# Weight-ring phases of a two-layer transformer kernel: the first tiles of a phase wait for the tile four back, and the two branches are merged tile by tile

## The chip, the cores and the metric

One core of one Trainium2 chip runs the whole program in one launch. The metric is device microseconds of that core, as the median of several executions. Smaller is better.

## The reference

Two layers run one after the other on 512 tokens of width 1024, all in float32. The first is a hybrid layer (neighbourhood attention beside a gated linear recurrence) with a gated convolutional feed-forward. The second is a layer with windowed attention beside a recurrent branch, a merge of the two branches, a squared-ReLU feed-forward and a gated per-layer embedding. The parts that the change touches are these:

```python
# first layer, feed-forward (D_FF = 2816)
a = rmsnorm(h, norm_ffn_pre) @ w_ffn_in
a = sum(ap[:, j:j + L] * conv_w[j] for j in range(CONV_W)) + conv_b
val, gate = a[..., :D_FF], a[..., D_FF:]
y = (jax.nn.gelu(gate, approximate=True) * val) @ w_ffn_out
return h + rmsnorm(y, norm_ffn_post)
...
# second layer, merge and feed-forward (D_FF_2 = 4096)
merged = gates[..., 0, :] * (attn @ w_up_attn[i]) + gates[..., 1, :] * (rw @ w_up_rwkv[i])
x = x + merged @ w_out[i]
hf = rms_norm(x, norm_ffn[i])
x = x + jnp.square(jax.nn.relu(hf @ w_ff1[i])) @ w_ff2[i]
hp = rms_norm(x, norm_ple[i])
x = x + (p[i] @ w_ple[i]) * jax.nn.sigmoid(hp @ w_ple_gate[i])
```

## The kernel before

**The ring.** All large products go through a ring of two weight buffers (`Ring`). A slot is 1 MB of weights. SP loads it (L205), ScalarE writes a rounded copy `w_hi` (L215 in `hi_slot`), and VectorE writes the remainder `w_lo` (L228 in `lo_slot`), which counts the semaphore `split`. TensorE then multiplies three times for each row block (`three_pass`, L240 to L242: hi by hi, lo by hi, hi by lo). Feature rows lie on the partitions and tokens run along the free dimension, so an output tile is 128 features by 512 tokens, or two halves of 258 tokens in the first feed-forward.

**Phases and tiles.** A `Phase` is one product: `count` slots of `tiles` output tiles each. `c0` is the number of tiles of all phases ahead of it, so tile `t` of a phase is number `c0 + t` of the ring. There are four PSUM places for tiles (`outs`, `whole`); tile after tile takes them in turn, so a tile's place was last used four tiles earlier. TensorE counts `tile_done` at the end of a tile. VectorE or ScalarE reads the tile out and counts `tile_free`. `gemm_slot` (L262) holds TensorE's waits:

```python
    pe.wait_ge(R.split, 2 * q + r + 1)
...
        if past(j, (len(outs) + ph.tiles - 1) // ph.tiles) or (isinstance(t, int) and t >= len(outs)):
            pe.wait_ge(R.tile_free, ph.c0 + t - len(outs) + 1)
        elif m == 0 and isinstance(j, int) and j == 0 and ph.c0:
            pe.wait_ge(R.tile_free, ph.c0)
```

From its fifth tile on, a phase waits for the tile four back. The first tile of a phase waits until every tile of the phase ahead has been read out (L274), and its tiles 2 to 4 don't wait. With `ready`, the first tile also waits before each row block for the operand rows that the other engines are still making.

**First feed-forward** (`ffn_block`, tiles named `f_...`, ring `w_...`). Six phases alternate: into[0] (9 slots), out[0] (4), into[1] (8), out[1] (4), into[2] (5), out[2] (4). VectorE reads an `into` tile out at L1508 (`f_a<-f_bank`), convolves it (L1510, L1513), multiplies by the gelu (L1519) and writes the remainder of the hidden row (L1523, which counts `y_done`); ScalarE helps at L1433 to L1443. Tiles of out[0] are read out by ScalarE (L1448 in `first_sum`), those of out[1] and out[2] by VectorE (L1534 in `more_sum`). The first slot of out[2] is `paired_slot` (L1384): all row blocks but the last of both tiles, and then the last ones.

**Second layer's end** (`merge_block`, tiles named `g_...`). Phases: `up` (4 slots of 4 tiles), `out` (4 of 2), four pairs `ff1[g]`, `ff2[g]` (4 of 2 each), `ple` (1 of 8), `pgate` (4 of 2). In `up`, ScalarE applies the sigmoid to a gate tile (L2949, counts `gate_open`), and VectorE multiplies the product by it (L3025, counts `tile_free`). Tiles 0 to 7 are the first branch, 8 to 15 the second. In slots 2 and 3, after the four multiplications, VectorE adds the branches of four tiles (L3029, counts `both`), ScalarE copies each sum to `u_hi` (L2953, counts `m_hi`), and VectorE writes the four remainders `u_lo` (L3032, counts `m_done`). The phase `out` starts row block k of its first tile when `m_done` has reached k + 1. Read-outs are at L3005 (`out`, `ff2`), L3050 (`ff1`), L3066 (`ple`) and L3077 (`pgate`). Here each slot's `hi_next` and `lo_next` split the next slot's weights at the head of a slot, in the queues of ScalarE and VectorE. All engines run their queues in the order in which the code is written; the loops of four slots are unrolled.

Of the kernel before, what the change touches and what calls it, by code (L numbers as in the profile page):

```python
# [14 lines left out]
F32 = mybir.dt.float32  # L15
F32R = mybir.dt.float32r
U8 = mybir.dt.uint8
ALU = mybir.AluOpType
# [5 lines left out]
KT = D // P  # L24
# [234 lines left out]
    lo_slot(dve, nc, R, q + 1, r)  # L259


def gemm_slot(pe, nc, R, ph, j, q, r, u_hi, u_lo, outs, rows=range(KT), cols=SLOT, ready=None, then=None):  # L262

    pe.wait_ge(R.split, 2 * q + r + 1)
    for m in range(ph.tiles):
        place = (r * ph.tiles + m) % len(outs)
        t = ph.tiles * j + m  # L270
        if past(j, (len(outs) + ph.tiles - 1) // ph.tiles) or (isinstance(t, int) and t >= len(outs)):
            pe.wait_ge(R.tile_free, ph.c0 + t - len(outs) + 1)
        elif m == 0 and isinstance(j, int) and j == 0 and ph.c0:
            pe.wait_ge(R.tile_free, ph.c0)  # L274
        for part, (out, tok) in enumerate(outs[place]):
            for k, row in enumerate(rows):
                if ready and part == 0 and isinstance(t, int) and t == 0:
                    pe.wait_ge(ready[0], ready[1] + k + 1)
                at = k * cols + m * P
                last = three_pass(nc, out, R.hi[:, r, at:at + P], R.lo[:, r, at:at + P],  # L280
                                  u_hi[:, row, tok], u_lo[:, row, tok], k == 0, k == len(rows) - 1)
        last.then_inc(R.tile_done, 1)
        if then:
            then(m)
# [1001 lines left out]
def ffn_block(nc, io, C, PV, h, rms, block, R, into, out, groups, u_hi, u_lo, acc, before):  # L1286

    with ExitStack() as ctx:
# [49 lines left out]
        @block.tensor  # L1338
        def _(pe):
            pe.wait_ge(wo_added, KT - 1)  # L1340
            sum_tokens(pe, nc, C, bank[:, 4, :], wo_sum, T, TG, True, False)
            pe.wait_ge(wo_squared, KT)
            sum_tokens(pe, nc, C, bank[:, 4, :], wo_sq[:, (KT - 1) % 2, :], T, TG, False, True).then_inc(tok_sum, 1)
            pe.wait_ge(tok_diag, 1)
            spread_tokens(pe, nc, C, [bank[:, 0, :], bank[:, 1, :]], diag, T, TG).then_inc(row_done, 1)

            def first_slot(j, q, r):

                pe.wait_ge(R.split, 2 * q + r + 1)
                for k in range(KT):  # L1350
                    pe.wait_ge(u_done, k + 1)
                    for m in range(2):
                        at = k * SLOT + m * P
                        for half, tok in outs[2 * r + m]:
                            last = three_pass(nc, half, R.hi[:, r, at:at + P], R.lo[:, r, at:at + P],
                                              u_hi[:, k, tok], u_lo[:, k, tok], k == 0, k == KT - 1)
                        if k == KT - 1:
                            last.then_inc(R.tile_done, 1)
                    pe.wait_ge(h_squared, k + 1)
                    sum_tokens(pe, nc, C, bank[:, 3, :], h_sq[:, k % 2, :], T, TG, k == 0, k == KT - 1).then_inc(h_summed, 1)  # L1360

            def second_slot(j, q, r):

                pe.wait_ge(R.split, 2 * q + r + 1)
                pe.wait_ge(scaled, KT)
                for m in range(2):
                    for half, tok in outs[2 * r + m]:
                        for k in range(KT):
                            at = k * SLOT + m * P
                            last = three_pass(nc, half, R.hi[:, r, at:at + P], R.lo[:, r, at:at + P],  # L1370
                                              u_hi[:, k, tok], u_lo[:, k, tok], k == 0, k == KT - 1)
                    last.then_inc(R.tile_done, 1)
                    if m == 0:
                        pe.wait_ge(tok_diag, 2)
                        spread_tokens(pe, nc, C, [bank[:, 2, :], bank[:, 3, :]], diag, T, TG).then_inc(row_done, 1)
                        pe.wait_ge(row_read, 1)

            def into_slot(g, j, q, r):
                if g == 0 and isinstance(j, int) and j < 2:
                    (first_slot, second_slot)[j](j, q, r)  # L1380
                else:
                    gemm_slot(pe, nc, R, into[g], j, q, r, u_hi, u_lo, outs)

            def paired_slot(ph, q, r, rows, first):  # L1384

                pe.wait_ge(R.split, 2 * q + r + 1)
                pe.wait_ge(R.tile_free, ph.c0)
                for ks in (range(len(rows) - 1), [len(rows) - 1]):
                    for m in range(2):
                        out = whole[(r * 2 + m) % len(whole)][0][0]  # L1390
                        for k in ks:
                            pe.wait_ge(y_done, first + k + 1)
                            at = k * SLOT + m * P
                            last = three_pass(nc, out, R.hi[:, r, at:at + P], R.lo[:, r, at:at + P],
                                              y_hi[:, rows[k], :], y_lo[:, rows[k], :], k == 0, k == len(rows) - 1)
                        if k == len(rows) - 1:
                            last.then_inc(R.tile_done, 1)

            def out_slot(g, j, q, r):
                if g == 2 and isinstance(j, int) and j == 0:  # L1400
                    paired_slot(out[g], q, r, places[g], 8 * g)
                else:
                    gemm_slot(pe, nc, R, out[g], j, q, r, y_hi, y_lo, whole, places[g], ready=(y_done, 8 * g))

            for g, (t0, count) in enumerate(groups):
                each_slot(pe, into[g], lambda j, q, r, g=g: into_slot(g, j, q, r))
                each_slot(pe, out[g], lambda j, q, r, g=g: out_slot(g, j, q, r))

        @block.scalar
        def _(act):  # L1410
# [32 lines left out]
                nc.scalar.activation(y_hi[:, bass.ds(place, 1), :].rearrange("p o n -> p (o n)"), c[:, r, 0, 2:NEAR], ACT.Copy).then_inc(y_hi_done, 1)  # L1443

            def first_sum(j, q, r):
                for m in range(2):
                    act.wait_ge(R.tile_done, out[0].c0 + 2 * j + m + 1)
                    nc.scalar.activation(sum_x[:, bass.ds(2 * j + m, 1), :].rearrange("p o n -> p (o n)"), bank[:, 2 * (2 * r + m), :],  # L1448
                                         ACT.Copy).then_inc(R.tile_free, 1)
                hi_ahead(act, nc, R, out[0], j, q, r)  # L1450
# [19 lines left out]
        def _(dve):  # L1470
# [31 lines left out]

            def hidden(ph, t0, j, q, r):
                t = t0 + j
                for m in range(2):
                    dve.wait_ge(R.tile_done, ph.c0 + 2 * j + m + 1)
                    src = bank[:, 2 * (2 * r + m):2 * (2 * r + m) + 2, 1:part + 1]
# [1279 lines left out]
def merge_block(nc, io, C, PV, h, attn_t, rw_t, gate_pre):  # L2787

    with ExitStack() as ctx:
# [80 lines left out]
        def _(pe):  # L2870
# [9 lines left out]
                pe.wait_ge(tok_diag, n)  # L2880
                spread_tokens(pe, nc, C, [bank[:, 5, :]], diag, P, NB).then_inc(row_done, 1)

            def products(ph, hi, lo, rows=range(KT), cols=SLOT, ready=None, then=None):
                each_slot(pe, ph, lambda j, q, r: gemm_slot(pe, nc, R, ph, j, q, r, hi, lo, outs, rows, cols, ready,
                                                            then and (lambda m: then(j, m))))

            def after_first(j, m):
                if j == 0:
# [16 lines left out]
                products(ff2[g], u_hi, u_lo, ready=(relu_done, KT * g))  # L2905
            pe.wait_ge(p_done, 1)
            products(ple, p_hi, p_lo, range(2), D, then=after_ple)
            products(pgate, y_hi, y_lo, ready=(u_done, KT), then=after_gate)

        @block.scalar  # L2910
        def _(act):
# [33 lines left out]
            def up_slot(j, q, r):  # L2945
                hi_next(act, nc, R, up, j, q, r)
                act.wait_ge(gate_loaded[j], 16)
                for t in range(4 * j, 4 * j + 4):
                    nc.scalar.activation(branch[:, t, :], branch[:, t, :], ACT.Sigmoid).then_inc(gate_open, 1)  # L2949
                if j >= 2:  # L2950
                    for t in range(4 * (j - 2), 4 * (j - 2) + 4):
                        act.wait_ge(both, t + 1)
                        nc.scalar.activation(u_hi[:, t, :], branch[:, t, :], ACT.Copy).then_inc(m_hi, 1)  # L2953

            each_slot(act, up, up_slot)
            act.wait_ge(p_loaded, 16)
# [29 lines left out]
        def _(dve):  # L2986
# [32 lines left out]
            def up_slot(j, q, r):  # L3019
                lo_next(dve, nc, R, up, j, q, r)  # L3020
                for m in range(4):
# [1 line left out]
                    dve.wait_ge(R.tile_done, up.c0 + t + 1)  # L3023
                    dve.wait_ge(gate_open, t + 1)
                    nc.vector.tensor_tensor(branch[:, t, :], bank[:, m, :], branch[:, t, :], ALU.mult).then_inc(R.tile_free, 1)  # L3025
                if j >= 2:
                    for t in range(4 * (j - 2), 4 * (j - 2) + 4):
                        dve.wait_ge(R.tile_free, up.c0 + KT + t + 1)
                        nc.vector.tensor_tensor(branch[:, t, :], branch[:, t, :], branch[:, KT + t, :], ALU.add).then_inc(both, 1)  # L3029
                    for t in range(4 * (j - 2), 4 * (j - 2) + 4):  # L3030
                        dve.wait_ge(m_hi, t + 1)
                        nc.vector.tensor_tensor(u_lo[:, t, :], branch[:, t, :], u_hi[:, t, :].bitcast(F32), ALU.subtract).then_inc(m_done, 1)  # L3032

            each_slot(dve, up, up_slot)
            dve.wait_ge(p_hi_done, 1)
# [194 lines left out]
```

## Time and profile before

| | us |
|---|---|
| median of 3 runs | 1904.34 |
| lowest and highest | 1903.39, 1904.81 |
| span of the profiled execution | 1902.2 |
| around the span, against the median | 2.1 |
| TensorE matmuls busy | 1761.9 (93% of the span) |
| VectorE busy | 1020.4 (54%) |
| ScalarE busy | 650.3 (34%) |
| GpSimd busy | 88.4 (5%) |

The span runs from the first to the last instruction of one profiled execution. The device time holds some 2 us more, and a time of the profiled execution itself is not given apart from its span. The first feed-forward takes the stretch from about 440 to 804 us, and `merge_block` that from about 1377 us to the end. Busy time of matmuls counts a pipelined matmul's whole modelled length, so a gap between two matmuls is read from their starts.

### The profile page before, as it was taken

The numbers are of one execution on the slowest core, as the hardware profiler recorded it, in microseconds if no ns is written. First come the engines' busy times: TensorE is split into PE (matmuls) and PEld (weight loads), VectorE is DVE, ScalarE is ACT, GpSimd is POOL, SyncE is SP. The second block draws the span as 40 slices with busy tenths as digits, with TensorE's granted clock in tenths as the row PEclk, the third lists the DMA queues.
The fourth block names the chain that finished last, engine by engine and source line by source line (L and its number), as shares of the span: only waits on it lengthen the run. The fifth ranks groups of instructions, "written<-read, shape, count | busy, mean of one in ns | idle before, by whom it ended". The sixth has DMA issues, their size and how long they took to land. (4 is left out here: it accounts for less than half of the span.)

```text
span 1902.2 us, 38594 instructions
## 1 busy us (share of the span) xinstructions
PE 1761.9 (93%) x17168; PEld 1517.4 (80%) x17168; DVE 1020.4 (54%) x1527; ACT 650.3 (34%) x1067; POOL 88.4 (5%) x115
## 2 busy tenths in 40 slices
PE   6998999889999999999999988887589999999998
PEld 5888877889979979897777777777468887888877
DVE  3235675555735636557664455654656535353554
ACT  3243244533433423433333333332244312121232
POOL 7000000010000000100000000000002000000020
PEclk8999999989999999979999999999889999999999
DMA  5211120211222222312222100000052222222221
GB/s 165 89 68 45 56 89 23 90 45 67 89 103 92 94 89 89 111 64 88 78 95 73 56 14 4 5 4 9 4 230 89 92 107 89 91 97 100 89 89 67
DMA packets 29132, 144.57 MB, mean 76 GB/s; under 512 B 6315, under 2 KB 9659, under 8 KB 14380
## 3 DMA queue, kind: packets, MB, share of 16 engines
q1 hardware_dynamic: 24828, 133.58, 19.7%
q0 software_dynamic: 3856, 7.87, 1.5%
q8 instruction: 132, 2.16, 0.5%
q10 hardware_dynamic: 288, 0.73, 0.1%
q14 instruction: 28, 0.23, 0.0%
HBM read 134.82 MB, written 8.91 MB: 76 GB/s over the span
## 5 line engine op out<-in xcount | busy, mean ns | idle before, releaser
L228 DVE TENSOR_TENSOR w_w_lo<-w_w_raw,w_w_hi 128x2048 fp32r<-128x2048 f32 x66 | 151.2, 2292 | 182.5 <-ACT w_w_hi L215 182.1
L240 PE MATMUL f_bank<-u_hi,w_w_hi 128*128 128x258 f32 x704 | 202.5, 288 | 6.7 <-DVE u_lo L1481 4.2
L241 PE MATMUL f_bank<-u_hi,w_w_lo 128*128 128x258 f32 x704 | 201.3, 286 | 0.0
L242 PE MATMUL f_bank<-u_lo,w_w_hi 128*128 128x258 f32 x704 | 199.9, 284 | 0.0
L240 PE MATMUL g_bank<-g_y_hi,g_w_hi 128*128 128x512 f32 x384 | 151.2, 394 | 17.0 <-DVE g_w_lo L228 12.7
L241 PE MATMUL g_bank<-g_y_hi,g_w_lo 128*128 128x512 f32 x384 | 150.2, 391 | 0.0
L242 PE MATMUL g_bank<-g_y_lo,g_w_hi 128*128 128x512 f32 x384 | 150.2, 391 | 0.0
L215 ACT ACTIVATE g_w_hi<-g_w_raw 128x2048 fp32r<-128x2048 f32 x45 | 85.9, 1909 | 167.7 <-PE g_bank L242 165.5
L240 PEld LDWEIGHTS f_bank<-u_hi,w_w_hi 128*128 128x128 f32 x704 | 134.2, 191 | 8.0 <-issue 7.2
L215 ACT ACTIVATE w_w_hi<-w_w_raw 128x2048 fp32r<-128x2048 f32 x66 | 125.8, 1906 | 32.0 <-PE f_bank L242 32.0
L242 PEld LDWEIGHTS f_bank<-u_lo,w_w_hi 128*128 128x128 f32 x704 | 135.0, 192 | 0.0
L228 DVE TENSOR_TENSOR g_w_lo<-g_w_raw,g_w_hi 128x2048 fp32r<-128x2048 f32 x45 | 108.3, 2408 | 48.9 <-ACT g_w_hi L215 48.8
L241 PEld LDWEIGHTS f_bank<-u_hi,w_w_lo 128*128 128x128 f32 x704 | 134.5, 191 | 0.0
L240 PE MATMUL g_bank<-g_u_hi,g_w_hi 128*128 128x512 f32 x320 | 125.1, 391 | 4.2 <-issue 4.2
L242 PE MATMUL g_bank<-g_u_lo,g_w_hi 128*128 128x512 f32 x320 | 124.5, 389 | 0.0
L241 PE MATMUL g_bank<-g_u_hi,g_w_lo 128*128 128x512 f32 x320 | 124.5, 389 | 0.0
L1716 PE MATMUL a_bank<-u_hi,w_w_hi 128*128 128x512 f32 x240 | 98.3, 409 | 2.3 <-DVE shift L2034 1.6
L240 PEld LDWEIGHTS g_bank<-g_y_hi,g_w_hi 128*128 128x128 f32 x384 | 72.6, 189 | 34.3 <-issue 19.7
L1718 PE MATMUL a_bank<-u_hi,w_w_lo 128*128 128x512 f32 x240 | 98.0, 408 | 0.0
L1720 PE MATMUL a_bank<-u_lo,w_w_hi 128*128 128x512 f32 x240 | 98.0, 408 | 0.0
L242 PEld LDWEIGHTS g_bank<-g_y_lo,g_w_hi 128*128 128x128 f32 x384 | 72.6, 189 | 15.4
L241 PEld LDWEIGHTS g_bank<-g_y_hi,g_w_lo 128*128 128x128 f32 x384 | 72.7, 189 | 15.0
(516 smaller groups left out, 3948.7 us busy)
## 6 DMA issues: line engine op xcount, KB each, us to landing
g_w_raw<-in_w_ff SPq DMA_DIRECT2D x32, 1024.0 KB, 4.8
w_w_raw<-in_w_in SPq DMA_DIRECT2D x30, 1024.0 KB, 4.8
w_w_raw<-in_w_ffn_in SPq DMA_DIRECT2D x22, 1024.0 KB, 4.8
w_w_raw<-in_w_ffn_out SPq DMA_DIRECT2D x12, 1024.0 KB, 4.8
w_w_raw<-in_w_o SPq DMA_DIRECT2D x4, 1024.0 KB, 5.0
gate_pre<-rw_t POOLq DMA_DIRECT2D x16, 256.0 KB, 2.3
g_w_raw<-in_w_up SPq DMA_DIRECT2D x4, 1024.0 KB, 9.0
g_branch<-gate_pre SPq DMA_DIRECT2D x4, 1024.0 KB, 12.3
```

The source lines that it names most:

```text
L215: nc.scalar.activation(R.hi[:, r, 0:size], R.raw[:, r, 0:size], ACT.Copy).then_inc(R.hi_done, 1)
L228: nc.vector.tensor_tensor(R.lo[:, r, 0:size], R.raw[:, r, 0:size], R.hi[:, r, 0:size].bitcast(F32), ALU.subtract).then_inc(R.split, 1)
L240: nc.tensor.matmul(out, w_hi, u_hi, start=start, stop=False)
L241: nc.tensor.matmul(out, w_lo, u_hi, start=False, stop=False)
L242: return nc.tensor.matmul(out, w_hi, u_lo, start=False, stop=stop)
L1716: nc.tensor.matmul(tile_bank(g), w_hi, u_hi[:, k, :], start=k == 0, stop=False)
L1718: nc.tensor.matmul(tile_bank(g), w_lo, u_hi[:, k, :], start=False, stop=False)
L1720: last = nc.tensor.matmul(tile_bank(g), w_hi, u_lo[:, k, :], start=False, stop=k == KT - 1)
```

## The change

Tiles 1 to 4 of every phase that `gemm_slot` runs now wait for the tile four places back; `pgate` passes `back=2`, since its first place (it starts in an odd slot) was last used by the tile two back. `paired_slot` waits for two tiles fewer. Two waits are added that keep the order in which `tile_free` is counted by two engines. In `up`, the sigmoid, the sum's copy, the multiplication, the sum and the remainder of a tile now follow each other tile by tile in slots 2 and 3. Lines after L262 have moved by a few numbers: before and after stand L2949 and L2951 (sigmoid), L2953 and L2954 (copy), L3025 and L3026 (multiplication), L3032 and L3037 (remainder).

```diff
-def gemm_slot(pe, nc, R, ph, j, q, r, u_hi, u_lo, outs, rows=range(KT), cols=SLOT, ready=None, then=None):
+def gemm_slot(pe, nc, R, ph, j, q, r, u_hi, u_lo, outs, rows=range(KT), cols=SLOT, ready=None, then=None, back=None):
...
-        elif m == 0 and isinstance(j, int) and j == 0 and ph.c0:
-            pe.wait_ge(R.tile_free, ph.c0)
+        elif ph.c0:
+            pe.wait_ge(R.tile_free, ph.c0 + t - (back or len(outs)) + 1)
...
                 pe.wait_ge(R.split, 2 * q + r + 1)
-                pe.wait_ge(R.tile_free, ph.c0)
+                pe.wait_ge(R.tile_free, ph.c0 + 2 - len(whole))
...
             def first_sum(j, q, r):
+                if isinstance(j, int) and j == 0:
+                    act.wait_ge(R.tile_free, out[0].c0)
...
                 t = t0 + j
+                if ph is into[1] and isinstance(j, int) and j == 0:
+                    dve.wait_ge(R.tile_free, ph.c0)
...
-            products(pgate, y_hi, y_lo, ready=(u_done, KT), then=after_gate)
+            products(pgate, y_hi, y_lo, ready=(u_done, KT), then=after_gate, back=2)
...
                 for t in range(4 * j, 4 * j + 4):
                     nc.scalar.activation(branch[:, t, :], branch[:, t, :], ACT.Sigmoid).then_inc(gate_open, 1)
-                if j >= 2:
-                    for t in range(4 * (j - 2), 4 * (j - 2) + 4):
-                        act.wait_ge(both, t + 1)
-                        nc.scalar.activation(u_hi[:, t, :], branch[:, t, :], ACT.Copy).then_inc(m_hi, 1)
+                    if j >= 2:
+                        act.wait_ge(both, t - KT + 1)
+                        nc.scalar.activation(u_hi[:, t - KT, :], branch[:, t - KT, :], ACT.Copy).then_inc(m_hi, 1)
...
                     nc.vector.tensor_tensor(branch[:, t, :], bank[:, m, :], branch[:, t, :], ALU.mult).then_inc(R.tile_free, 1)
-                if j >= 2:
-                    for t in range(4 * (j - 2), 4 * (j - 2) + 4):
-                        dve.wait_ge(R.tile_free, up.c0 + KT + t + 1)
-                        nc.vector.tensor_tensor(branch[:, t, :], branch[:, t, :], branch[:, KT + t, :], ALU.add).then_inc(both, 1)
-                    for t in range(4 * (j - 2), 4 * (j - 2) + 4):
-                        dve.wait_ge(m_hi, t + 1)
-                        nc.vector.tensor_tensor(u_lo[:, t, :], branch[:, t, :], u_hi[:, t, :].bitcast(F32), ALU.subtract).then_inc(m_done, 1)
+                    if j >= 2:
+                        dve.wait_ge(R.tile_free, up.c0 + t + 1)
+                        nc.vector.tensor_tensor(branch[:, t - KT, :], branch[:, t - KT, :], branch[:, t, :], ALU.add).then_inc(both, 1)
+                        if t > KT:
+                            merged_low(t - KT - 1)
+                if j == 3:
+                    merged_low(KT - 1)
+
+            def merged_low(t):
+                dve.wait_ge(m_hi, t + 1)
+                nc.vector.tensor_tensor(u_lo[:, t, :], branch[:, t, :], u_hi[:, t, :].bitcast(F32), ALU.subtract).then_inc(m_done, 1)
```

What the merge's rewriting does to two queues, for slot 3 of `up` (the last four tiles) and the two instructions behind it. First ScalarE's queue, before (`g_w_hi` is the weight copy of the next slot, `g_branch` the sigmoid, `g_u_hi` the copy of the sum, `g_p_hi` a small operand of a later phase):

```order
L215 ACTIVATE g_w_hi<-g_w_raw 128x2048
L2949 ACTIVATE g_branch<-g_branch 128x512 x4
L2953 ACTIVATE g_u_hi<-g_branch 128x512 x4
L2957 ACTIVATE g_p_hi<-g_p_raw 128x1024
L215 ACTIVATE g_w_hi<-g_w_raw 128x2048 x2
```

and now:

```order
L215 ACTIVATE g_w_hi<-g_w_raw 128x2048
L2951 ACTIVATE g_branch<-g_branch 128x512
L2954 ACTIVATE g_u_hi<-g_branch 128x512
L2951 ACTIVATE g_branch<-g_branch 128x512
L2954 ACTIVATE g_u_hi<-g_branch 128x512
L2951 ACTIVATE g_branch<-g_branch 128x512
L2954 ACTIVATE g_u_hi<-g_branch 128x512
L2951 ACTIVATE g_branch<-g_branch 128x512
L2954 ACTIVATE g_u_hi<-g_branch 128x512
L2958 ACTIVATE g_p_hi<-g_p_raw 128x1024
```

The sigmoid of a tile now stands behind the copy of the tile before it; before, all four sigmoids stood ahead of the first copy. VectorE's queue for the same slot, before (`g_w_lo` is the weight remainder, L3025 the multiplication, L3029 the sum, L3032 the remainder):

```order
L228 TENSOR_TENSOR g_w_lo<-g_w_raw,g_w_hi 128x2048
L3025 TENSOR_TENSOR g_branch<-g_bank,g_branch 128x512 x4
L3029 TENSOR_TENSOR g_branch<-g_branch 128x512 x4
L3032 TENSOR_TENSOR g_u_lo<-g_branch,g_u_hi 128x512 x4
L3036 TENSOR_TENSOR g_p_lo<-g_p_raw,g_p_hi 128x1024
```

and now:

```order
L228 TENSOR_TENSOR g_w_lo<-g_w_raw,g_w_hi 128x2048
L3026 TENSOR_TENSOR g_branch<-g_bank,g_branch 128x512
L3029 TENSOR_TENSOR g_branch<-g_branch 128x512
L3037 TENSOR_TENSOR g_u_lo<-g_branch,g_u_hi 128x512
L3026 TENSOR_TENSOR g_branch<-g_bank,g_branch 128x512
L3029 TENSOR_TENSOR g_branch<-g_branch 128x512
L3037 TENSOR_TENSOR g_u_lo<-g_branch,g_u_hi 128x512
L3026 TENSOR_TENSOR g_branch<-g_bank,g_branch 128x512
L3029 TENSOR_TENSOR g_branch<-g_branch 128x512
L3037 TENSOR_TENSOR g_u_lo<-g_branch,g_u_hi 128x512
L3026 TENSOR_TENSOR g_branch<-g_bank,g_branch 128x512
L3029 TENSOR_TENSOR g_branch<-g_branch 128x512
```

Two remainders (L3037) follow the last sum. The remainder behind a tile's sum is that of the tile before it.

## Rows read from the trace of the kernel before

**Rows 1.** Waits of PE, 500 to 780 us: us in total, times, longest us.
```profile
PE f_bank L240 <- issue: 4.5, 3, 2.8
PE f_bank L240 <- DVE acc L1534: 0.9, 1, 0.9
PE f_bank L240 <- ACT acc L1448: 0.8, 1, 0.8
```

**Rows 2.** Waits of PE, 1430 us to the end.
```profile
PE g_bank L240 <- issue: 5.8, 7, 0.8
PE g_bank L240 <- DVE h L3005: 3.5, 4, 0.9
```

**Rows 3.** Timeline, ff1[1] to ff2[1]: start, length us, instruction, idle before and releaser.
```profile
1613.97 0.39 PE L242 MATMUL g_bank<-g_y_lo,g_w_hi 128*128 128x512 f32 x1
1614.40 0.69 DVE L3050 SCALAR_TENSOR_TENSOR g_branch<-g_bank,g_rows 128x512 f32<-128x512 f32 x1 [3.29 <-PE g_bank L242]
...
1615.19 0.47 PE L240 MATMUL g_bank<-g_u_hi,g_w_hi 128*128 128x512 f32 x1 [0.83 <-issue]
...
1615.50 0.39 PE L241 MATMUL g_bank<-g_u_hi,g_w_lo 128*128 128x512 f32 x1
```

**Rows 4.** Timeline of PE inside ff2[0]: the second row is a tile's start, with waits.
```profile
1558.45 0.39 PE L242 MATMUL g_bank<-g_u_lo,g_w_hi 128*128 128x512 f32 x1
1558.67 0.39 PE L240 MATMUL g_bank<-g_u_hi,g_w_hi 128*128 128x512 f32 x1
```

**Rows 5.** Timeline, into[0] to out[0], PE and then DVE.
```profile
526.36 0.28 PE L242 MATMUL f_bank<-u_lo,w_w_hi 128*128 128x258 f32 x1
529.47 0.47 PE L240 MATMUL f_bank<-f_y_hi,w_w_hi 128*128 128x512 f32 x1 [2.83 <-issue]
...
525.04 0.69 DVE L1523 TENSOR_TENSOR f_y_lo<-f_c,f_y_hi 128x512 fp32r<-128x512 f32 x1 [0.70 <-ACT f_y_hi L1443]
...
528.68 0.68 DVE L1508 TENSOR_TENSOR f_a<-f_bank,rms 128x514 f32<-128x514 f32 x1
```

**Rows 6.** Timeline, second slot of out[2]: its weight remainder, its first matmul.
```profile
775.97 2.29 DVE L228 TENSOR_TENSOR w_w_lo<-w_w_raw,w_w_hi 128x2048 fp32r<-128x2048 f32 x1
...
779.11 0.39 PE L240 MATMUL f_bank<-f_y_hi,w_w_hi 128*128 128x512 f32 x1
```

**Rows 7.** Timeline, pgate: read-out of its first tile, first matmul of its third.
```profile
1863.58 0.68 DVE L3077 TENSOR_TENSOR g_branch<-g_bank,g_rows 128x512 f32<-128x512 f32 x1
...
1864.13 0.39 PE L240 MATMUL g_bank<-g_y_hi,g_w_hi 128*128 128x512 f32 x1
```

**Rows 8.** Timeline of DVE in the last two slots of up.
```profile
1415.29 0.68 DVE L3025 TENSOR_TENSOR g_branch<-g_bank,g_branch 128x512 f32<-128x512 f32 x1
...
1433.43 2.49 DVE L3029 TENSOR_TENSOR g_branch<-g_branch 128x512 f32<-128x512 f32 x4
1435.84 2.49 DVE L3032 TENSOR_TENSOR g_u_lo<-g_branch,g_u_hi 128x512 fp32r<-128x512 f32 x4
```

**Rows 9.** Timeline of ACT there, and its sigmoids as a group (busy us, mean ns, idle).
```profile
1425.61 1.90 ACT L215 ACTIVATE g_w_hi<-g_w_raw 128x2048 fp32r<-128x2048 f32 x1
...
1434.15 2.44 ACT L2953 ACTIVATE g_u_hi<-g_branch 128x512 fp32r<-128x512 f32 x4 [4.55 <-DVE g_branch L3029]
1436.49 1.04 ACT L2957 ACTIVATE g_p_hi<-g_p_raw 128x1024 fp32r<-128x1024 f32 x1
...
L2949 ACT ACTIVATE g_branch<-g_branch 128x512 f32<-128x512 f32 x16 | 8.7, 616 | 0.0
```

**Rows 10.** Timeline of PE, up to out: up's last matmul, row block 4, second tile.
```profile
1432.40 0.39 PE L242 MATMUL g_bank<-g_y_lo,g_w_hi 128*128 128x512 f32 x1
...
1436.58 0.50 PE L240 MATMUL g_bank<-g_u_hi,g_w_hi 128*128 128x512 f32 x1
...
1439.44 0.39 PE L240 MATMUL g_bank<-g_u_hi,g_w_hi 128*128 128x512 f32 x1
```

**Rows 11.** Stretch around the longest of these gaps: length, busy us (PE, PEld, DVE, ACT, POOL), clock, DMA.
```profile
526.00:530.00 4.00, 1.17 (x8) 0.92 (x7) 2.44 (x4) 1.42 (x2) 0.00 (x0) 1.00 0.46 195
```

More of the change, by code:

```diff
@@ L2881, in spread, with products @@
                 spread_tokens(pe, nc, C, [bank[:, 5, :]], diag, P, NB).then_inc(row_done, 1)
-            def products(ph, hi, lo, rows=range(KT), cols=SLOT, ready=None, then=None):
+            def products(ph, hi, lo, rows=range(KT), cols=SLOT, ready=None, then=None, back=None):
                 each_slot(pe, ph, lambda j, q, r: gemm_slot(pe, nc, R, ph, j, q, r, hi, lo, outs, rows, cols, ready,
-                                                            then and (lambda m: then(j, m))))
+                                                            then and (lambda m: then(j, m)), back))
             def after_first(j, m):
```

## The prediction, before the changed kernel ran

> **What bounds the kernel now.** The table ahead has TensorE's matmuls busy for 93% of the span, so I looked first for the moments at which TensorE waits. The view of waits, taken for TensorE alone over the first feed-forward and over the second layer's end, answers that at once: 5 waits there [rows 1] and 11 here [rows 2]. That is one per change of phase, and all stand at L240, the first matmul of a tile. The view puts most of them down to "issue", so the releaser has to be read from the timeline. There [rows 3] the last matmul of ff1[1] starts at 1613.97, VectorE's read-out of that last tile runs from 1614.40 to 1615.09, and the next matmul starts at 1615.19, a hop of 0.10 us behind it. This is the wait for all tiles of the phase ahead. The place that the new tile goes to has been free for three tiles.
>
> Each such gap costs more than its printed idle time, since a printed matmul length contains pipelined time. In [rows 3] the starts lie 1.22 us apart, and inside a phase 0.22 to 0.23 [rows 4]: 0.99 us lost. The second matmul follows after 0.31 instead of 0.23: another 0.08. So 1.07 us are lost where 0.83 is printed, 0.24 more per gap, and I take that for all 16.
>
> **The change, part by part.**
>
> *The waits of the first tiles.* The printed gaps add up to 4.5 + 0.9 + 0.8 + 5.8 + 3.5 = 15.5 us [rows 1, 2]. With 16 x 0.24 = 3.8 that makes **19.3 us** if every one closes and nothing is late behind it. What must hold: at a phase's start TensorE now needs the tile four back, freed about three tiles ago, the weights of its slot, and its operand rows. In the phase pairs the weights were split one slot or more earlier. The operand rows of the last tile of ff1 come three VectorE steps behind that tile, while the first tile of ff2 asks for that row as its eighth. A row block is three matmuls, 0.68 us, so that is 7 x 0.68 = 4.8 us after its start.
>
> The longest gap, 2.83 us at into[0] to out[0] [rows 5], is the same wait with VectorE late: TensorE ended at 526.4, but VectorE reached the read-out of the last tile only at 528.68. The last row that out[0] asks for in its first tile is finished at 525.04 + 0.69 = 525.73, before TensorE gets there; the row of the last slot is kept for out[1]. So I count this gap as closed too: 3.1 of the 19.3 us.
>
> *Waits that are added.* Tiles 2 to 4 of a phase now have a wait that they lacked: 3 in each of 15 phases, 2 in out[2] behind its paired slot, 47 in all. A tile start with waits inside a phase, which ran into nothing late, lies 0.22 us behind the matmul ahead [rows 4], as any other. I price a wait that is long met at 0; the restart cost of 0.08 us [rows 3] bounds it from above (3.8 us for all 47), and nothing speaks for a gain. The two waits for the order of counting, in `first_sum` and `hidden`, are met when they come: ScalarE has waited for that same count in the line before, and VectorE's next instruction needs a tile that TensorE starts only then. The Trainium skill, page Perfetto Trace Analysis, section Identifying Dependency Chains, says that an instruction with waits on several engines may get extra semaphore instructions ahead of it; it gives no price, and this trace shows none at such a start.
>
> *What is late next, first place: out[2].* Its second slot starts at 779.11, and the weight remainder for it runs on VectorE from 775.97 to 778.26 [rows 6]. VectorE is held there by the last hidden rows, which hang on the end of into[2] and don't move. TensorE would now come at 779.11 - 1.07 = 778.04 and must stay until 778.26 + 0.10. With the restart that is **0.4 us given back**.
>
> *Second place: pgate.* With `back=2` its third tile waits for the read-out of its first, although its place was freed earlier. That read-out ends at 1863.58 + 0.68 = 1864.26, and the third tile starts at 1864.13 [rows 7]. Both hang on the end of the first tile, so they move together: 0.23 us to the hop's end and 0.08 for the restart, **0.3 us given back**.
>
> *Third place: the merge.* Here the order of the queues works against its aim. ScalarE's sigmoid of tile t + 1 stands behind the copy of the sum of tile t; the copy waits for the sum, the sum for the multiplication, and the multiplication of t + 1 for the sigmoid. So a ring of four steps runs on two engines. A dependent step starts 0.72 us behind the one ahead (sum at 1433.43, copy at 1434.15) [rows 8, 9]; a copy takes 2.34 / 4 = 0.585 to the next instruction, a sigmoid 0.616 [rows 9], plus a hop of 0.04. One turn: 0.72 + 0.72 + 0.585 + 0.616 + 0.04 = **2.68 us**, about the time of a tile of `up` on TensorE, so time lost at the start is not caught up. Before, four multiplications ran back to back.
>
> The first turn starts as before, at 1415.29 [rows 8]. Three turns on, tile 11 is multiplied at 1423.33; its sum's copy starts at 1424.77, the weight copy (1.90 us) [rows 9] behind it at 1425.36, and the weight remainder (2.29 us) [rows 6] ends at about 1429.55, near where it was. Tile 12 is multiplied at 1429.51, tile 15 at 1437.55. The remainders, 0.68 us each, of rows 5, 6 and 7 are then done at 1436.89, 1439.57 and 1440.33. Before, the last one was done at 1435.84 + 2.49 = 1438.33.
>
> TensorE now starts `out` at 1432.63, 0.23 behind the last matmul of `up` [rows 10]. Row block 5 would come 5 x 0.68 later, at 1436.03, and waits until 1436.94; block 6 then waits from 1437.70 until 1439.62; block 7 is just met, and the second tile starts at **1441.1**. Before, it started at 1439.44 [rows 10], and the one stall there, at 1436.58, is 0.05 behind the remainder that this way of counting puts at 1436.53. So this boundary, which is in the 19.3 us with a gain of 1.07, loses 1.7 instead: **2.8 us given back**. The bounds are a full gain (0 given back) and one more turn of delay (5.5).
>
> New waits of 0.9 and 1.9 us inside a tile could cost more than their length by the clock. The row shows that they shouldn't: the stretch with the 2.83 us gap has a granted clock of 1.00, the level of 2.4 GHz [rows 11]. The Trainium skill, page TensorE: Matmul & The Clock Gate, section The HAM clock gate, says that the slow clock is the default and idleness brings it back. By it a fall to 1.2 GHz could follow the stall; with the 6 matmuls of the last two row blocks at twice their 0.23 us the sum would be 1.4 us less. The trace does not agree for a gap of 2.83 us, and I count nothing.
>
> *The sum.* 19.3 - 0.4 - 0.3 - 2.8 = **15.8 us**. Against the profiled execution that is a span of 1902.2 - 15.8 = 1886.4. The median of the runs lies 2.1 us above that span, so the time is 1904.34 - 15.8 = **1888.5 us**, 0.8% less. What follows each stretch hangs on TensorE's last tile and moves along with it.
>
> **The rivals.**
>
> 1. *The merge gains as meant* (chance 0.10). If the turn were well shorter than a tile, the boundary would gain its 1.07: 18.6 us, **1885.7**. For it: the remainders no longer stand in a block of four. Against it: the order of ScalarE's queue and every duration above.
> 2. *The long gap stays* (0.10). Something else, a read-out that ScalarE or VectorE reaches late, would hold out[0] when its first wait is gone: 15.8 - 3.1 = 12.7, **1891.6**. Against it: the rows it needs are there at 525.73.
> 3. *The gain of the first feed-forward is lost again* (0.06), by the stage behind it waiting for work that didn't move: 5 gaps give 6.2 + 5 x 0.24 = 7.4, less 0.4; without them 8.8 are left, **1895.5**. The profile shows no such work.
> 4. *Each added wait costs a restart* (0.04): 3.8 us less gain, **1892.3**.
> 5. *The same mechanism, slower than before* (0.03). If a met wait in TensorE's queue cost more than 15.8 / 47 = 0.34 us, the change would lose. At 0.5 us each it would give 23.5 - 15.8 = 7.7 us more, **1912**. The start at 1558.67 [rows 4] speaks against it.
> 6. *The change does not open the boundaries* (0.03), because another wait ends at the same moment everywhere: **1904.3**. The 0.10 us hop behind the read-out [rows 3] says which wait ended last, but not how long the next one would.
>
> **How the numbers follow.** The forecast has 0.64. Its own range, from the restart costs and half a turn in the merge, is 1887 to 1890.5. From 1884.8 (rival 1 and the spread of the runs, 0.9) to 1893.0 (rivals 2 and 4) the range holds 0.88 by this count; I leave it there, since the merge's bounds reach as far. A measurement can tell about 0.2% (3.8 us) from no change. Faster: forecast and rivals 1 to 4, 0.94. Same: rival 6, 0.03. Slower: rival 5, 0.03.
>
> **What would show it.** Right: TensorE's waits at L240 disappear at 14 of the 16 boundaries; one remains at the second slot of out[2] and one at the third tile of pgate, each under 0.4 us; the first tile of `out` stalls twice, for about 0.9 and 1.9 us, on the merge's remainders, and ScalarE alternates sigmoid and copy about every 2.7 us. Wrong: a gap above 0.5 us at into[0] to out[0], no stall in the first tile of `out`, or small gaps at the starts of tiles 2 to 4.

## The result, and the profile after

| | before | after |
|---|---|---|
| median, us | 1904.57 (4 runs, 1903.39 to 1907.55) | 1892.83 (4 runs, 1886.36 to 1893.22) |
| ratio, 95% interval | | 0.9932, 0.9913 to 0.9951 |
| span of the profiled execution, us | 1902.2 | 1891.2 |
| mean granted clock there | 0.973 | 0.970 |

The change makes the kernel 0.7% faster, clear of 0.2%. The forecast was 1888.5 us in a range of 1884.8 to 1893.0. By the medians 11.7 us went and by the spans 11.0, where the sum said 15.8.

**The boundaries.** TensorE's waits in the profile after have no line between 490 and 790 us, where [rows 1] had five waits, and from 1410 us to the end there is one line, where [rows 2] had eleven (columns: us in total, times, longest us):

```profile
PE g_bank L240 <- DVE g_u_lo L3037: 2.6, 2, 1.7
```

The timeline after, at into[0] to out[0] (first pair, against [rows 5]) and at ff1[1] to ff2[1] (second pair, against [rows 3]); columns are start and length in us, then the instruction:

```profile
528.06 0.28 PE L242 MATMUL f_bank<-u_lo,w_w_hi 128*128 128x258 f32 x1
528.18 0.40 PE L240 MATMUL f_bank<-f_y_hi,w_w_hi 128*128 128x512 f32 x1
...
1610.36 0.39 PE L242 MATMUL g_bank<-g_y_lo,g_w_hi 128*128 128x512 f32 x1
1610.59 0.39 PE L240 MATMUL g_bank<-g_u_hi,g_w_hi 128*128 128x512 f32 x1
```

A phase's first matmul now starts 0.12 or 0.23 us behind the last one of the phase ahead, as inside a phase. Over all 16 boundaries the starts lay 1.11 to 1.26 us apart before, and 3.11 at the long one. Now each is 0.12 or 0.23. Summed over the 16, that is 18.0 us from start to start, and with the restart of the second matmul (0.08 each) 19.3, as in the sum.

**What was given back at out[2] and pgate.** The timeline after at both places (against [rows 6, 7]):

```profile
773.24 0.39 PE L242 MATMUL f_bank<-f_y_lo,w_w_hi 128*128 128x512 f32 x1
773.74 0.50 PE L240 MATMUL f_bank<-f_y_hi,w_w_hi 128*128 128x512 f32 x1
...
1852.48 0.39 PE L242 MATMUL g_bank<-g_y_lo,g_w_hi 128*128 128x512 f32 x1
1852.99 0.47 PE L240 MATMUL g_bank<-g_y_hi,g_w_hi 128*128 128x512 f32 x1
```

Both starts lie 0.50 us apart in place of 0.23: 0.27 each, and with the restart 0.35. They are too short to be printed as waits.

**The merge.** ScalarE's timeline after, in the last slot of `up`, shows the ring (L2954 is the copy of the sum, L2951 the sigmoid of the next tile; in brackets the idle time before, and what ended it). In [rows 9] the four copies were one row:

```profile
1426.12 0.63 ACT L2954 ACTIVATE g_u_hi<-g_branch 128x512 fp32r<-128x512 f32 x1 [3.17 <-DVE g_branch L3029]
1426.66 0.61 ACT L2951 ACTIVATE g_branch<-g_branch 128x512 f32<-128x512 f32 x1
1428.83 0.63 ACT L2954 ACTIVATE g_u_hi<-g_branch 128x512 fp32r<-128x512 f32 x1 [1.55 <-DVE g_branch L3029]
1429.37 0.62 ACT L2951 ACTIVATE g_branch<-g_branch 128x512 f32<-128x512 f32 x1
1431.54 0.63 ACT L2954 ACTIVATE g_u_hi<-g_branch 128x512 fp32r<-128x512 f32 x1 [1.55 <-DVE g_branch L3029]
```

A turn takes 1428.83 - 1426.12 = 2.71 us. VectorE waits in it for each sigmoid, and its remainders come one by one (against [rows 8]):

```profile
1427.38 0.69 DVE L3026 TENSOR_TENSOR g_branch<-g_bank,g_branch 128x512 f32<-128x512 f32 x1 [0.69 <-ACT g_branch L2951]
1430.09 0.69 DVE L3026 TENSOR_TENSOR g_branch<-g_bank,g_branch 128x512 f32<-128x512 f32 x1 [0.69 <-ACT g_branch L2951]
...
1431.42 0.69 DVE L3037 TENSOR_TENSOR g_u_lo<-g_branch,g_u_hi 128x512 fp32r<-128x512 f32 x1
...
1432.79 0.69 DVE L3026 TENSOR_TENSOR g_branch<-g_bank,g_branch 128x512 f32<-128x512 f32 x1 [0.68 <-ACT g_branch L2951]
...
1434.13 1.47 DVE L3037 TENSOR_TENSOR g_u_lo<-g_branch,g_u_hi 128x512 fp32r<-128x512 f32 x2
```

TensorE in the first tile of `out` (against [rows 10]):

```profile
1427.77 0.39 PE L240 MATMUL g_bank<-g_u_hi,g_w_hi 128*128 128x512 f32 x1
...
1432.17 0.50 PE L240 MATMUL g_bank<-g_u_hi,g_w_hi 128*128 128x512 f32 x1 [0.84 <-DVE g_u_lo L3037]
...
1434.87 0.80 PE L240 MATMUL g_bank<-g_u_hi,g_w_hi 128*128 128x512 f32 x1 [1.74 <-DVE g_u_lo L3037]
1435.46 0.63 PE L241 MATMUL g_bank<-g_u_hi,g_w_lo 128*128 128x512 f32 x1
1435.89 0.63 PE L242 MATMUL g_bank<-g_u_lo,g_w_hi 128*128 128x512 f32 x1
...
1437.60 0.63 PE L240 MATMUL g_bank<-g_u_hi,g_w_hi 128*128 128x512 f32 x1
```

Row block 5 waits 0.84 us and block 6 waits 1.74, forecast as 0.9 and 1.9. But behind the second stall the matmuls start 0.43 us apart, not 0.23, into the second tile and up to 1440.98. The stretches after show why (columns: length, busy us of PE, PEld, DVE, ACT, POOL with counts, granted clock, DMA share, GB/s; against [rows 11]):

```profile
1428.00:1434.00 6.00, 4.29 (x18) 2.92 (x16) 4.53 (x8) 2.31 (x4) 0.00 (x0) 1.00 0.15 59
1434.00:1441.00 7.00, 6.13 (x15) 4.80 (x16) 5.62 (x6) 3.38 (x3) 0.00 (x0) 0.51 0.05 6
1441.00:1889.00 448.00, 444.78 (x1985) 368.44 (x1983) 222.91 (x226) 120.41 (x117) 27.47 (x14) 1.00 0.27 94
```

From 1434 to 1441 the granted clock is 0.51: the 1.2 GHz level. On either side it is 1.00. It falls at 1434.1, while TensorE still stands in the second stall, and rises again at 1440.9.

### The profile page after: what moved, and what is told of

The parts are those of the page before. It is cut to its first block and busy times, and to the rows that moved or that the text cites. A ratio compares the mean times of both kernels' runs of the same rounds, so it can differ in the third digit from the quotient of the medians.

```text
span 1891.2 us, 38611 instructions
## 1 busy us (share of the span) xinstructions
PE 1762.4 (93%) x17168; PEld 1521.7 (80%) x17168; DVE 1020.7 (54%) x1527; ACT 650.2 (34%) x1067; POOL 88.5 (5%) x115
```

## The experiments

Two theories were open. **The clock**: the ring makes stalls in `out`, and the stalls bring the slow clock, which costs about as much as the stalls. **Scatter**: the slow stretch at 1434 us is one of the many that every profile of this kernel has in its earlier stages, and is there by chance. The first four kernels below ran on one chip, the next two on a second and the last four on a third; each time the kernel before was timed beside them, at 1901.68 us (17 runs, 1891.33 to 1906.65), 1900.98 us (19 runs, 1894.59 to 1903.53) and 1900.5 us (11 runs, 1893.22 to 1905.04). In all runs one measure leaves the earlier stages out: the time from the first matmul of `out` to the first of ff1[0], where no other boundary lies (before: 1433.62 to 1478.51, 44.89 us, which includes the wait at its end).

### The new waits alone

`gemm_slot`, `paired_slot` and the two ordering waits are those of the change; the merge is the old one.

```diff
-                    if j >= 2:
-                        act.wait_ge(both, t - KT + 1)
-                        nc.scalar.activation(u_hi[:, t - KT, :], branch[:, t - KT, :], ACT.Copy).then_inc(m_hi, 1)
+                if j >= 2:
+                    for t in range(4 * (j - 2), 4 * (j - 2) + 4):
+                        act.wait_ge(both, t + 1)
+                        nc.scalar.activation(u_hi[:, t, :], branch[:, t, :], ACT.Copy).then_inc(m_hi, 1)
...
```

> Only the waits are changed; the merge keeps its old order. The account by stalls: the phase boundaries close (19.3 us), less 0.4 at out[2] and 0.3 at pgate. At up to out nothing is gained, since the remainders come when they came before: the first tile of out starts 1.0 us earlier and stalls once, for about 1.2 us, before row block 4, and its second tile starts where it did. That is 17.5 us less than before, a time of about 1887. If the slow clock at the start of out comes from the two stalls of the new merge order, it is not seen here (granted clock 1.00). Rival: the slow spell belongs to the earlier start of out or to chance; then it is seen here too, and the time is about 1890.

Measured: 1884.51 us, ratio 0.9924 (0.9897 to 0.9951). TensorE's waits from 1415 to 1450 us:

```profile
PE g_bank L240 <- DVE g_u_lo L3034: 1.1, 1, 1.1
```

One stall of 1.1 us is left, the clock stays at 1.00 behind it, and `out` takes 44.91 us against 49.49 in the change. So the old merge order, with the new waits, is the better one at this place: the new one, as the change has it, costs 4.6 us there.

### ScalarE's sigmoids first

The change with one alteration: in a slot, ScalarE does its four sigmoids ahead of its four copies. VectorE keeps the new order.

```diff
-                    if j >= 2:
-                        act.wait_ge(both, t - KT + 1)
+                if j >= 2:
+                    for t in range(4 * j, 4 * j + 4):
+                        act.wait_ge(both, t - KT + 1)
```

> The change, but in slots 2 and 3 of up ScalarE runs the four sigmoids ahead of the four copies; VectorE keeps the order tile by tile. The account by stalls: the ring of four steps is cut, the multiplication of a tile waits for TensorE alone, the last remainder is done some 3 us after the last tile of up, and the first tile of out does not stall. No slow clock there. 18.9 us less than before, a time of about 1885.7, and 2 to 3 us less than the change without a slow spell. Rival, stalls are not the matter and the slow spell is chance: no faster than the change, whose runs lie from 1886.4 to 1893.2.

Measured: 1882.1 us, ratio 0.9915 (0.9884 to 0.9945). No wait is left at `out`, it takes 43.52 us, and the stretch over the boundary has the full clock (columns as above):

```profile
1420.00:1441.00 21.00, 21.00 (x94) 17.40 (x93) 15.92 (x18) 8.84 (x10) 3.48 (x2) 1.00 0.26 94
```

The ring was thus what delayed the merge: cutting the link from copy to sigmoid removes the stalls and the slow stretch together.

### The same, and pgate without its wait

```diff
-        elif ph.c0:
+        elif ph.c0 and t < (back or len(outs)):
```

The third and fourth tiles of `pgate` no longer wait for the tile two back; every other tile waits as in the change.

> As the kernel with the sigmoids first, and the third and fourth tile of pgate have no wait (their places were freed tiles ago, and the second tile waited for a later count). The account: the stall of 0.3 us at the third tile of pgate goes; 19.2 us less than before, about 1885.4. Rival: another wait ends there at the same time, and nothing changes.

Measured: 1882.65 us, ratio 0.9907 (0.9876 to 0.9938). The start of pgate's third tile no longer lags, and from the first matmul of `out` to the end of the span 457.0 us pass instead of 457.4. The gain is too small for the times to show beside the kernel with the sigmoids first.

### The change again, on that chip

> The change itself, again. If the slow clock at the start of out follows from the two stalls, its profile shows the spell of about 7 us there again, and most runs lie near 1893. If it is chance, it is missing in some. The two stalls themselves (0.8 and 1.7 us) must be there in either case, and the slow spells between 1020 and 1350 us differ in number from profile to profile.

Measured: 1883.86 us, ratio 0.9928 (0.9907 to 0.9949). That most runs would lie near 1893 missed: two of the eleven lie above 1891. The slow stretch at the start of `out` is there again, 6.8 us long from 1421 us on, and `out` takes 49.45 us. The times of the four kernels of this chip overlap: the change's eleven runs reach from 1880.12 to 1892.07, those of the kernel with the sigmoids first from 1877.76 to 1886.38.

### The merge alone

The old waits with the new merge order: the diff's parts in `up` alone.

> Only the merge is changed; the waits of first tiles are as before. The account: out now waits for the last read-out of up, which the ring of four steps puts 4.7 us later, so TensorE stands idle for about 5.5 us instead of 0.8 and the second tile of out starts 4.4 us later than before. A slow clock after so long a wait would add up to 3 us more. Slower than before by 4.4 to 7.5 us: 1909 to 1912. Rival, the new merge order is harmless by itself: within 1 us of before.

Measured: 1907.98 us against 1900.98 before, ratio 1.0033 (1.0016 to 1.005): slower, by 7.0 us by the medians, where 4.4 to 7.5 were expected. Without the new waits TensorE waits at the start of `out` for the read-out of all of `up`'s tiles, and the last multiplication is the one that the ring delays (TensorE's waits from 1425 to 1445 us):

```profile
PE g_bank L240 <- issue: 5.7, 1, 5.7
```

The clock is at half again for 6.8 us. It falls at 1432.4, within the stall, so that 4.3 of them lie behind its end at 1434.9. This kernel also has the old wait at into[0] to out[0], the same 2.83 us as in [rows 5], and there its trace reads:

```profile
524.34 0.28 PE L242 MATMUL f_bank<-u_lo,w_w_hi 128*128 128x258 f32 x1
527.45 0.47 PE L240 MATMUL f_bank<-f_y_hi,w_w_hi 128*128 128x512 f32 x1 [2.83 <-issue]
527.75 0.53 PE L241 MATMUL f_bank<-f_y_hi,w_w_lo 128*128 128x512 f32 x1
528.08 0.63 PE L242 MATMUL f_bank<-f_y_lo,w_w_hi 128*128 128x512 f32 x1
528.51 0.63 PE L240 MATMUL f_bank<-f_y_hi,w_w_hi 128*128 128x512 f32 x1
```

The matmuls behind the gap start 0.43 us apart: half the clock, for 3.4 us. It falls only 0.4 us after TensorE has started again, so the row of [rows 11], which ends 0.53 us behind the gap, could hardly show it. The stretches of the merge alone around its gap, and then that of before behind its own (columns as above):

```profile
520.00:528.00 8.00, 5.17 (x41) 4.94 (x40) 5.73 (x7) 2.06 (x3) 0.00 (x0) 0.99 0.36 133
528.00:535.00 7.00, 7.00 (x25) 5.56 (x24) 5.09 (x5) 3.34 (x5) 0.00 (x0) 0.77 0.19 57
...
530.00:800.00 270.00, 266.68 (x1760) 245.78 (x1759) 141.39 (x147) 92.11 (x94) 6.46 (x6) 1.00 0.27 94
```

The kernel before did keep 1.00 behind the gap, as the prediction said, but that was one outcome of two.

### The first feed-forward alone

The new waits in `paired_slot` and in the first layer's phases only; the second layer as before (`back=0` there keeps the old wait).

```diff
+        elif back == 0:
+            if m == 0 and j == 0 and ph.c0:
+                pe.wait_ge(R.tile_free, ph.c0)
         elif ph.c0:
             pe.wait_ge(R.tile_free, ph.c0 + t - (back or len(outs)) + 1)
```

> Only the waits of the first feed-forward are changed; everything behind it is as before. The account: 7.4 less 0.4, so 7.0 us less, a time of about 1897.5, and the shift is there at 780 us and, up to slow spells of the clock, still at 1380 us. Rival, the stage behind gives it back: the shift is 7 us at 780 us and nearly gone at 1380 us, time about 1904.

Measured: 1892.36 us against 1900.98, ratio 0.996 (0.9945 to 0.9975), 8.6 us by the medians. By the traces the kernel lies 7.0 us further ahead at 780 us than at 420 us, and it is still as far ahead at 1026. At 1380 us, which the expectation names, it is 10 us further ahead than at 420, since the slow stretches of the two traces differ between 1100 and 1380. So the gain of the first feed-forward is the size forecast and isn't lost behind it: rival 3 falls.

### The copies one tile later, the two stalls as one, and both earlier kernels again

Four kernels on a third chip. In the first, ScalarE copies the sum of a tile behind the next tile's sigmoid, so that a sigmoid waits for no sum of the tile just ahead:

```diff
-                    if j >= 2:
-                        act.wait_ge(both, t - KT + 1)
-                        nc.scalar.activation(u_hi[:, t - KT, :], branch[:, t - KT, :], ACT.Copy).then_inc(m_hi, 1)
+                    if t > KT:
+                        copy(t - KT - 1)
+                if j == 3:
+                    copy(KT - 1)
```

> ScalarE copies the sum of a tile one sigmoid later, so that no sigmoid waits for a sum. Theory (the ring of sigmoid, multiplication, sum and copy made the stalls in the first tile of out, and these brought the half clock): no stall above 0.3 us there, granted clock 1.00 from 1421 to 1441, and the same time as with the four sigmoids ahead of the four copies, within 3 us; 2 to 6 us less than the change as it was. Rival (the half clock at this place comes from the start of the phase itself, not from the stalls): 6.8 us at 0.51 remain after the start of out and the time is that of the change, within 2 us.

In the second, TensorE takes row block 5 of the first tile of `out` only when row 6 is there too; nothing else of the change is altered:

```diff
-                    pe.wait_ge(ready[0], ready[1] + k + 1)
+                    pe.wait_ge(ready[0], ready[1] + k + 1 + (k in ready[2:]))
...
-            products(out, u_hi, u_lo, ready=(m_done, 0))
+            products(out, u_hi, u_lo, ready=(m_done, 0, KT - 3))
```

> The change with its two stalls put into one: TensorE takes row block 5 of the first tile of out only when row 6 is there too. The stall starts where the first one did and ends where the second one did, about 3.5 us, and the second tile starts 0.68 us later than with two stalls, were the clock full in both. Theory A (a stall of this length brings the half clock, in one piece or two): 5 to 7 us at about 0.5 follow, and the time is that of the change, 0 to 2 us more. Theory B (one gap leaves the clock at 1.00, as the 2.83 us gap of the kernel before did; two gaps close together lower it): clock 1.00 behind the stall, and 1 to 3 us less than the change.

> The four sigmoids of a slot ahead of its four copies, once more, on another chip. Theory: no stall and no half clock at the start of out, 2 to 6 us less than the change. Rival (the difference of the first runs was scatter): the same as the change within 1 us.

> The change itself, beside the three others on one chip. Theory: stalls of about 0.8 and 1.7 us and then 6.8 us at about 0.5 in the first tile of out, as in its two earlier profiles; 11 to 18 us less than the kernel before. Rival: the clock at this place is scatter, and this profile has 1.00 there, with the second tile of out about 3 us earlier.

Measured, against 1900.5 us before:

| kernel | median, us (lowest to highest) | ratio (95% interval) |
|---|---|---|
| copies one tile later | 1878.58 (1878.09 to 1884.58) | 0.9899 (0.9877 to 0.9921) |
| sigmoids first | 1884.27 (1876.62 to 1887.94) | 0.9906 (0.9884 to 0.9928) |
| the change | 1886.66 (1884.66 to 1891.03) | 0.9936 (0.9916 to 0.9956) |
| the change, one stall | 1888.88 (1884.27 to 1891.73) | 0.9936 (0.9916 to 0.9956) |

The one stall is 3.53 us long, and TensorE goes on behind it at the slow clock at once (TensorE's timeline of that kernel):

```profile
1428.03 0.39 PE L242 MATMUL g_bank<-g_u_lo,g_w_hi 128*128 128x512 f32 x1
1431.95 0.80 PE L240 MATMUL g_bank<-g_u_hi,g_w_hi 128*128 128x512 f32 x1 [3.53 <-DVE g_u_lo L3037]
1432.54 0.63 PE L241 MATMUL g_bank<-g_u_hi,g_w_lo 128*128 128x512 f32 x1
1432.97 0.63 PE L242 MATMUL g_bank<-g_u_lo,g_w_hi 128*128 128x512 f32 x1
```

The slow clock lasts 6.8 us, from 1431.1 on, so theory A held: the stall need not come in two pieces. The time is 2.2 us above the change's, just outside the 0 to 2 expected, with equal ratios.

The change's third profile has the same stalls, but the slow clock behind them ends sooner:

```profile
1428.25 0.79 PE L240 MATMUL g_bank<-g_u_hi,g_w_hi 128*128 128x512 f32 x1 [1.73 <-DVE g_u_lo L3037]
1428.84 0.63 PE L241 MATMUL g_bank<-g_u_hi,g_w_lo 128*128 128x512 f32 x1
...
1430.98 0.58 PE L240 MATMUL g_bank<-g_u_hi,g_w_hi 128*128 128x512 f32 x1
1431.39 0.39 PE L241 MATMUL g_bank<-g_u_hi,g_w_lo 128*128 128x512 f32 x1
```

That is 3.4 us in place of 6.8, so the expectation of 6.8 missed in its length. Its time is 13.8 us below that of before, where 11 to 18 were expected; the kernel with the sigmoids first lies 2.4 us below it, where 2 to 6 were.

With the copies one tile later the stretch over the boundary is full again:

```profile
1420.00:1441.00 21.00, 21.00 (x95) 17.38 (x94) 12.15 (x12) 7.57 (x8) 3.49 (x2) 1.00 0.29 100
```

Its median is 8.1 us below the change's, more than the 2 to 6 expected, and 5.7 below the kernel with the sigmoids first, where 3 were allowed. The traces don't bear out a difference between these two. In both, 457.4 us pass from the first matmul of `out` to the end of the span; the kernels differ nowhere ahead of the merge, and what the profiled runs differ in (1419.40 and 1428.73 us to that matmul) lies almost all there.

All traces with the new waits in `out`, sorted by what TensorE does there (us):

| kernel | stalls printed there | half clock there | first matmul of `out` to ff1[0] | to the end of the span |
|---|---|---|---|---|
| sigmoids first (twice), with pgate, copies later | none | none | 43.52 each | 457.4, 457.4, 457.0, 457.4 |
| new waits alone | 1.1 | none | 44.91 | 458.8 |
| the change | 0.84, 1.74 | 6.8 | 49.49 | 463.4 |
| the change again | 0.82, 1.73 | 6.8 | 49.45 | 463.4 |
| the change, third | 0.83, 1.73 | 3.4 | 48.13 | 462.0 |
| the change, one stall | 3.53 | 6.8 | 50.13 | 464.0 |

Scatter is out as the explanation at this place: half clock is there in all five traces with over 2 us of stalls about the start of `out` (the merge alone is the fifth), and in none of the others. In these five it begins 0.3 to 0.9 us ahead of the end of the stall (2.5 in the merge alone).

## Why the prediction was right, and where it was off

**The direction, the places and the gain of the boundaries were right.** The 16 boundaries gave the 19.3 us that were summed, the long gap at into[0] among them, so rival 2 falls. out[2] and pgate took back about 0.35 us each, where 0.4 and 0.3 stood. No small gap appears at the starts of tiles 2 to 4: rivals 4 and 5 fall, and a met wait on TensorE costs nothing that the trace shows. Rival 6 falls with the boundaries, rival 3 with the run of the first feed-forward alone.

**The ring was right.** A turn takes 2.71 us for 2.68 summed, and it lies where the sum put it: the last multiplication starts 5.02 us behind the first matmul of `out` (1432.79 and 1427.77), and 4.92 were forecast (1437.55 and 1432.63). Without the ring `out` takes 43.52 us, and the stalls of the change, start to start, are 1.00 and 1.91 us (1.23 and 2.14 less 0.23). Rival 1 falls for the change, but the kernels with the sigmoids first show that the merge would have gained as meant with another order of ScalarE's queue.

**The term that was mis-sized is "by the clock", which was counted as nothing.** Of the 49.49 - 43.52 = 5.97 us that the change loses in `out`, 2.9 are the stalls. The other 3.1 are slower matmuls: 0.1 behind the first stall, and 3.0 at the half clock behind the second, in 12 steps of 0.43 us in place of 0.23 and one at each end of them (0.59 and 0.40). The prediction took one row, the clock of 1.00 behind a 2.83 us gap, as showing that this wouldn't happen. That row ends 0.53 us behind the gap, and the merge alone shows the same gap with half the clock from 0.4 us behind it. The Trainium skill, page TensorE: Matmul & The Clock Gate, section The HAM clock gate, was the better guide: idleness brings the slow clock back. The traces agree: about the five stalls of over 2 us at the start of `out` the clock fell to half while TensorE stood, for 6.8 us in four of them. The 1.4 us worked out beside it counted the first tile alone, and the traces show 1.36 us there (the second tile starts 9.83 us behind the first, and 8.47 were forecast); the slow clock then ran on into the second tile.

**The rest of the shortfall.** Of the sum 4.8 us didn't come by the spans, and 3.1 of them are this term. About 2 us were lost ahead of `out`, and the other terms came out some 0.3 us better than summed. Of the 2 us, 1.7 are there when the feed-forward begins: most of them arise at 168 us, where the kernel after has 3.4 us at half clock and the trace of before has none. The other 0.4 us come between 1100 and 1430 us, where it has two such stretches, at 1202 and 1287 us, that the trace of before lacks, and lacks one, at 1337 us. The change touches nothing there. Such stretches come and go between profiles of one kernel: the three profiles of the change come to `out` at 1427.77, 1414.98 and 1421.16 us. So ratios of medians can't settle 2 us here, while the stretch from `out` on can. What makes these stretches come and go was not tried, nor what makes one at `out` 3.4 us long and the others 6.8.

**What was luck.** The time lies inside the range, 0.2 us from its end. That end, 1893.0, had been put there for rivals 2 and 4, and neither of them came; a half clock had no part in it.

**The better version.** With ScalarE's sigmoids ahead of the copies, or the copies one tile later, the stage from `out` on takes 457.4 us instead of 462.0 to 463.4, and the old merge order with the new waits takes 458.8. The four timings of these kernels have ratios of 0.9899 to 0.9915, the three of the change 0.9928 to 0.9936. On the third chip all five runs with the copies one tile later lie below all six of the change. Which of the two orders is better stays open.

## What to carry to other kernels

When two engines are interleaved tile by tile, write down which instruction each queue puts between two links of the chain: one copy ahead of the next tile's sigmoid closed a ring of four dependent steps, and its turn of 2.7 us could not catch up with a tile of 2.7 us. Price a new TensorE stall of about 3 us at up to about twice its length, since the clock behind it may be at half (the stalls here of 2.6 and 3.5 us cost 4.6 to 6.6 in all); one profile with a full clock behind such a gap is no proof that it stays, and the stretch to read begins where TensorE starts again. And judge a change on the stretch that it touches when the stages ahead of it scatter by more than the gain.

## What the runs showed of the hardware

- Behind the same gap the granted clock differs between executions: 2.83 us at into[0] to out[0] left it at 1.00 in one trace and at half for 3.4 us in another, of two kernels that are alike up to there; the stalls of 0.84 and 1.74 us brought 6.8, 6.8 and 3.4 us at half. The Trainium skill, page TensorE: Matmul & The Clock Gate, section The HAM clock gate, says of a kernel's start that the number of slow matmuls varies between runs of one kernel. These traces show the same behind a stall in its middle.
- The clock can fall before or after TensorE starts again: in the change 0.76 us ahead of the stall's end, at the 2.83 us gap of the merge alone 0.4 us behind it.
- The single stall of 1.1 us (one trace), and the boundary gaps of 0.8 to 0.9 in three traces, left the clock at 1.00.
- At half clock matmuls of 128x512 start 0.427 us apart, at full clock 0.227. A stall of 2.6 us in `out` thus cost 4.6 or 6.0 us in all.
